# Low-rank products of the two directions of a pair on two halves of TensorE's array

**Trace summary.** One profiled execution on the slowest core, in us unless ns is written; L12 is line 12 of the kernel. 1 busy time (PEld: TensorE's weight loads), 2 busy tenths in 40 slices (PEclk: granted clock), 3 DMA queues, 4 the chain that ended last, 5 costly groups with the idle time before them and its releaser, 6 DMA issues.

```text
span 2065.3 us, 24689 instructions
## 1 busy us (share of the span) xinstructions
PE 1745.5 (85%) x8026; PEld 859.4 (42%) x8026; DVE 1315.0 (64%) x3384; ACT 632.1 (31%) x1490; POOL 1162.6 (56%) x1555
## 2 busy tenths in 40 slices
PE   7998999999998998998999877777777776877776
PEld 2544445787775743444444322222222222222222
DVE  1278873566654786655657666676666666766654
ACT  3245522355444342222322222223222222222221
POOL 2100001654453567766667777776777776777773
PEclk9999999999999999999999999999999999999999
DMA  7366645544438799999999999999999999999996
GB/s 255 96 204 212 211 157 141 133 116 106 111 99 297 268 368 409 405 404 405 406 405 410 409 410 409 409 409 401 409 409 409 409 409 383 396 409 410 409 409 249
DMA packets 282153, 659.64 MB, mean 319 GB/s; under 512 B 71248, under 2 KB 120496, under 8 KB 282032
## 3 DMA queue, kind: packets, MB, share of 16 engines
q0 software_dynamic: 150336, 552.67, 67.6%
q1 hardware_dynamic: 131696, 105.46, 17.2%
HBM read 635.49 MB, written 22.54 MB: 319 GB/s over the span
## 4 chain that ended last, share of the span: by engine, by line
PE 36%; DMA 29%; POOL 14%; DVE 12%; issue 7%; ACT 2%; SPq 1%; DVEq 0%; POOLq 0%; ACTq 0%
DMA arena<-in_peer_v_dram,arena 24%; POOL arena L1588 13%; PE banks L1987 9%; PE banks L2694 4%; DMA arena<-in_peer_u_dram,arena 4%; PE banks L2008 3%; PE banks L1116 3%; PE banks L555 2%; PE banks L2598 2%; DVE arena L1927 2%; DVE arena L955 2%; PE banks L1092 1%; PE banks L1489 1%; PE banks L1069 1%; PE banks L1135 1%
## 5 line engine op out<-in xcount | busy, mean ns | idle before, releaser
L1987 PE MATMUL banks<-arena 128*128 128x512 f32 x1984 | 948.4, 608 | 247.9 <-DMA arena<-in_peer_v_dram,arena 229.8
L1927 DVE CUSTOM_DVE_ANT_0 arena<-arena,banks 128x1024 f32<-128x1024 f32 x512 | 623.6, 1220 | 398.3 <-DMA arena<-in_peer_u_dram,arena 398.2
L1987 PEld LDWEIGHTS banks<-arena 128*128 128x128 f32 x1984 | 347.3, 190 | 836.9 <-issue 469.9
L1588 POOL DMA_INDIRECT arena<-in_peer_v_dram,arena x504 | 472.3, 937 | 217.7 <-PE banks L1987 109.4
L1588 POOL DMA_INDIRECT arena<-in_peer_u_dram,arena x512 | 482.8, 943 | 185.3 <-issue 133.6
L1641 ACT ACTIVATE arena<-arena 128x128 f32<-128x128 f32 x496 | 190.3, 400 | 696.2 <-PE banks L1987 695.5
L1116 PE MATMUL banks<-arena 64*64 64x64 f32 (+1 forms) x2688 | 106.9, 229 | 8.6 <-DVE arena L979 3.6
L2598 PE MATMUL banks<-arena 128*128 128x512 f32 x224 | 109.2, 594 | 0.7 <-ACT arena L2256 0.7
L1116 PEld LDWEIGHTS banks<-arena 64*64 64x64 f32 x2688 | 94.3, 135 | 18.6 <-DVE arena L979 4.6
L2694 PE MATMUL banks<-arena 128*128 128x512 f32 x192 | 85.9, 604 | 1.3 <-issue 1.3
L2008 PE MATMUL banks<-arena 128*128 128x384 f32 x256 | 85.5, 485 | 0.8 <-ACT arena L1351 0.8
(11 more groups left out here) (326 smaller groups left out, 2103.3 us busy)
## 6 DMA issues: line engine op xcount, KB each, us to landing
arena<-in_w_mod_dram SPq DMA_DIRECT2D x18, 1024.0 KB, 7.1
arena<-in_peer_wq_dram SPq DMA_DIRECT2D x16, 1024.0 KB, 12.5
arena<-in_w_in_dram SPq DMA_DIRECT2D x27, 512.0 KB, 8.1
arena<-in_peer_u_dram,arena POOLq DMA_INDIRECT x512, 16.6
arena<-in_peer_v_dram,arena POOLq DMA_INDIRECT x512, 16.6
arena<-in_w_mod_dram SPq DMA_DIRECT2D x3, 2048.0 KB, 11.2
bk_scratch<-arena POOLq DMA_DIRECT2D x8, 768.0 KB, 4.3
kr_scratch<-arena POOLq DMA_DIRECT2D x8, 768.0 KB, 6.0
```

The lines of the kernel that those rows point to most:

```text
L1588: pool.indirect_dma_start(ring[:, j % RING, :], None, table, bass.IndirectOffsetOnAxis(ap=idx[:, hi % 4, j:j + 1].bitcast(U32), axis=0)).t ...
L1927: nc.vector.tensor_tensor_reduce(u_ring[:, j % RING, :], u_ring[:, j % RING, :], h2cur, 1.0, 0.0, ALU.mult, ALU.add, acts[:, h % 2, j:j + ...
L1987: m = nc.tensor.matmul(PO[h][:, :], diag[:, j % 4], v_ring[:, j % RING, 512 * h:512 * h + 512], start=hp == 0 and j == 0, stop=hp == HEADS ...
```

**Old kernel.**

| what | value |
| --- | --- |
| median of 3 runs | 2071.07 us (2066.93 to 2074.58) |
| the profiled execution, its span | 2066.91 us, 2065.3 us |
| mean granted TensorE clock | 0.991 of full speed |
| busy: PE, DVE, ACT, POOL | 1745.5, 1315.0, 632.1, 1162.6 us |
| L2618, one record of a low-rank product, 128x512 | 590 / 592 / 1199 ns (least, median, most), 32 records |
| TensorE's idle time before L2618 | 12.1 us until ScalarE's L2278 |

**Computes.**

```python
# 512 latent tokens behind 256 context tokens, 8 heads of 64, d = 0 forward, 1 backward
(xb, xc_gate, xc, r, k, v, g_lo, wf_lo, wb_lo, af_lo, ab_lo) = jnp.split(h @ w_in, COL_SPLITS, axis=-1)
r, k, v = _token_shift(r, ...), _token_shift(k, ...), _token_shift(v, ...)
kk = k_h * k_k
kk = kk * lax.rsqrt(jnp.sum(kk * kk, axis=-1, keepdims=True) + 1e-12)
for d, (lo_w, lo_a, s0) in enumerate(((wf_lo, af_lo, s0_fwd), (wb_lo, ab_lo, s0_bwd))):
    logw = -jax.nn.softplus(-(decay_w0[d] + jnp.tanh(lo_w) @ decay_w2[d])) - 0.5
    decay = heads(jnp.exp(-jnp.exp(logw)))
    a = heads(jax.nn.sigmoid(iclr_a0[d] + lo_a @ iclr_a2[d]))
    k_d = k_h * (1 + (a - 1) * k_a_h)
    s_fin, y_d = _wkv_scan(s0, r_h, decay, k_d, v_h, kk, a, reverse=(d == 1))
```

**Patch.** A low-rank product now takes 64 rows of the array for each direction, the forward one in rows 0 to 63 and the backward one in rows 64 to 127, issued one after the other into banks of their own: the decay in banks 5 and 6 (forward) and 3 and 4 (backward), the rate in 5 and 6 and in 0 and 1. The backward products move from behind the sums of squares to the forward ones; ScalarE's backward sigmoids move ahead likewise, and the counts of the semaphores follow. Banks 3 and 4 are also those of the v projection (`project(2, 3, 4, ...)`), banks 0 and 1 those of the k projection.

```diff
+    LOW_RANK_BANKS = [[(5, 6), (5, 6)], [(3, 4), (0, 1)]]
...
-                act.wait_ge(aux_products, 7 * p + [[1, 2], [4, 6]][d][which])
+                act.wait_ge(aux_products, 7 * p + [[1, 3], [2, 4]][d][which])
 
                 if which == 0 and (d or not first):
                     act.wait_ge(decay_sums, 2 * p + d)
...
-                bx, bc = (0, 1) if (d, which) == (1, 0) else (5, 6)
+                bx, bc = LOW_RANK_BANKS[d][which]
...
                 move_row(2 * p - 1)
+            aux(1, 0)
             aux(0, 1)
+            aux(1, 1)
...
             move_row(2 * p)
-            aux(1, 0)
             factors(0)
             move_parts(p, 1)
...
-            aux(1, 1)
             factors(1)
...
-        def low_rank(d, which, bx=5, bc=6):
+        def low_rank(which):
 
             src = [lo_w, lo_a][which]
-            nc.tensor.matmul(psum[bx][:, 0:T], lora[:, d, which, :], src[:, TC:TT], start=True, stop=True)
-            nc.tensor.matmul(psum[bc][:, 0:TC], lora[:, d, which, :], src[:, 0:TC], start=True, stop=True).then_inc(aux_products, 1)
+            for d, rows in enumerate((LOW, HIGH)):
+                nc.tensor.matmul(psum[LOW_RANK_BANKS[d][which][0]][:, 0:T], lora[rows, d, which, :], src[rows, TC:TT], start=True, stop=True)
+            for d, rows in enumerate((LOW, HIGH)):
+                nc.tensor.matmul(psum[LOW_RANK_BANKS[d][which][1]][:, 0:TC], lora[rows, d, which, :], src[rows, 0:TC], start=True,
+                                 stop=True).then_inc(aux_products, 1)
...
             if not first:
-                pe.wait_ge(aux_evacuated, 6 * p)
-            low_rank(0, 0)
+                pe.wait_ge(aux_evacuated, 6 * p - 1)
+            low_rank(0)
...
+            parts_of_row(p, 0, first)
             pe.wait_ge(aux_evacuated, 6 * p + 1)
-            low_rank(0, 1)
-            parts_of_row(p, 0, first)
+            pe.wait_ge(projections_evacuated, 3 * p + 4)
+            low_rank(1)
+            pe.wait_ge(aux_evacuated, 6 * p + 2)
             project(2, 3, 4, 16 * p + 32)
             sum_of_parts(2 * p)
-            pe.wait_ge(aux_evacuated, 6 * p + 2)
+            pe.wait_ge(aux_evacuated, 6 * p + 3)
             pe.wait_ge(kk_ready, p + 1)
...
-            pe.wait_ge(projections_evacuated, 3 * p + 4)
-            low_rank(1, 0, 0, 1)
             parts_of_row(p, 1, False)
...
-            pe.wait_ge(aux_evacuated, 6 * p + 3)
-            low_rank(1, 1)
```

More of the change, by code:

```diff
@@ L2312, in pair @@
             nc.scalar.activation(vraw[:, CO:CO + TC], psum[4][:, 0:TC], ACT.Identity).then_inc(projections_evacuated, 1)
-            act.wait_ge(aux_products, 7 * p + 3)
+            act.wait_ge(aux_products, 7 * p + 5)
             nc.scalar.activation(t2[:, TC:TT], psum[5][:, 0:T], ACT.Sqrt, bias=eps[:, 1:2])
@@ L2326, in pair @@
             nc.scalar.activation(VSb[DH:P, :, 0:DH], v_c[DH:P], ACT.Identity).then_inc(vs_ready, 1)
-            act.wait_ge(aux_products, 7 * p + 5)
+            act.wait_ge(aux_products, 7 * p + 6)
             nc.scalar.activation(gate[:, p, :], psum[2][:, 0:T], ACT.Identity).then_inc(aux_evacuated, 1)
-            aux(1, 1)
             factors(1)
@@ L2429, in cumulate @@
             def cumulate(d):
-                dve.wait_ge(aux_evacuated, 6 * p + [1, 4][d])
+                dve.wait_ge(aux_evacuated, 6 * p + 1 + d)
                 if d or not first:
@@ L2445, in products @@
                 dve.wait_ge(decay_factors, 2 * p + d + 1)
-                dve.wait_ge(aux_evacuated, 6 * p + [2, 6][d])
+                dve.wait_ge(aux_evacuated, 6 * p + 3 + d)
                 if not first:
@@ L2477, in pair @@
             shift(vraw, XO, T, v_sh, TC, C0_V, MP_V, MN_V).then_inc(shifted, 1)
-            dve.wait_ge(aux_evacuated, 6 * p + 3)
+            dve.wait_ge(aux_evacuated, 6 * p + 5)
             link(nc.vector.reciprocal(t2, t2))
@@ L2486, in pair @@
             cumulate(1)
-            dve.wait_ge(aux_evacuated, 6 * p + 6)
+            dve.wait_ge(aux_evacuated, 6 * p + 4)
             nc.vector.tensor_copy(bias4, par[:, p + 1, W0_F:W0_F + 4]).then_inc(pair_biases, 1)
@@ L2680, in _ @@
         pe.wait_ge(projections_evacuated, 3 * PAIRS + 3)
-        pe.wait_ge(aux_evacuated, 6 * PAIRS - 1)
+        pe.wait_ge(aux_evacuated, 6 * PAIRS)
         credit(pe, stage3_vector_done, 2)
```

**After the run.** The kernel now needs 1.8% more time.

| | before | after |
| --- | --- | --- |
| median | 2070.14 us, 8 runs (2066.93 to 2074.58) | 2107.92 us, 8 runs (2105.85 to 2108.61) |
| ratio | 1 | 1.018, 95% interval 1.0169 to 1.0192 |
| the profiled execution, its span | 2066.91 us, 2065.3 us | 2113.49 us, 2111.6 us |
| mean granted TensorE clock | 0.991 | 0.976 |
| conv products begin, in the profile | 265.11 us | 302.56 us |

The kernel is slower by 37.8 us.

A forecast was written before the change was run, and what follows sets the result against it. The prediction took VectorE to bound the kernel from the second pair on. Three pairs losing 9.9 us each, 29.7 us, were added as 30 to 2071 us, giving 2101 us, between 2092 and 2108.

The forecast's parts named there:

- VectorE sets the pace from the second pair on: Pairs 2 to 4: VectorE's instructions lie nearly back to back, and the change removes no link from its chain of waits.
- The wait of 9.9 us a pair, three times: Ahead of the third projection: the backward sigmoid waits for VectorE's subtraction, so v's shift begins 9.9 us later in three pairs.
- takes the same 10.4: Third projection: starting at 158.8 us instead of 146.32, it was to last 10.4 us as before and end at 169.2.
- the sum of 29.7: Whole loop: three pairs losing 9.9 us each, 29.7 us in total.
- In the first pair it loses nothing: First pair: VectorE's subtraction is done before the third projection's turn, so no time is lost.
- the other side that the prediction weighed: First and last pair: wait hidden, only shorter low-rank products count, some 5 us, for 2066 us; within 0.5% had chance 0.05.
- The low-rank products lie in TensorE's slack: Low-rank products on TensorE: those that the change may overlap fall in its idle time, off the VectorE chain; no size given.

**Why the prediction was right, and which term was too small.**

**The cause is a wait that the new order exported from one engine to two others.** It cost 12 to 13 us in each of three pairs. There is one buffer for both directions' decay. Moved ahead, ScalarE's backward sigmoid had to wait for VectorE's forward sums, and in the new order and banks the projection of v could not start until that sigmoid was done. With a second decay buffer and all else as changed, the kernel took 2069.3 us (ratio to before 0.9994, interval 0.9985 to 1.0004) instead of 2107.9: within that interval, the whole loss is gone.

**VectorE sets the pace from the second pair on: right.** A pair took 48.05 us before, VectorE busy in 42.9 of them, and the lateness of v was added to it nearly whole: in the second pair VectorE waited 11.90 us for v, and the pair took 11.97 us longer. This is also why the change could gain so little: with the wait taken away and the overlap kept, the pair takes 48.0 us again.

**The wait of 9.9 us a pair, three times: right in place and size, at the upper clock.** The prediction let the third projection (v) start when VectorE's subtraction and one sigmoid were over, and added its 10.4 us and an eviction. (It says that this projection now writes banks 3 and 4; it did so before too. New is that the backward decay product lies in them first.) With TensorE kept busy during the wait by matmuls that serve nothing else, a pair took 58.02 us, 9.97 more than before.

**The term that was mis-sized: "takes the same 10.4".** Behind 10 to 11.5 us of idleness TensorE's granted clock was 0.50, and the three projections took 12.42, 13.12 and 13.48 us from their first step to the next product, where they took 10.42 before. That is 7.8 us that the sum of 29.7 lacked. With TensorE kept busy the projection took 10.42 us again and the conv products began 7.77 us earlier; the kernel took 2099.7 us (median of four runs, one of them at 2110.7). The prediction gave no part of its range to the clock, and the measured 2107.9 us lies just under the upper end of 2092 to 2108: that it still fell inside is luck. The Trainium skill, in "TensorE: Matmul & The Clock Gate", section "Part 1: The HAM clock gate", says that the throttled clock is the default and that activity releases it. The trace agrees, with 0.73 on average over the idle stretch and 0.50 behind it.

**"In the first pair it loses nothing": nearly right.** It lost 0.50 us. In the profiles the second pair begins 0.94 us earlier than before, but 1.44 us of lead were there ahead of the first low-rank product, where the profile of before had run some matmuls at a granted clock of 0.50. Before, only the two forward products stood ahead of the v projection (1.30 and 1.38 us to the next start); now each takes the backward one along (1.49 us). So the other side that the prediction weighed, some 5 us gained from shorter products in the first and last pair, did not come: the chain of waits had not run through the backward products before. The account in the profiles: ahead of the first low-rank product -1.44, the first pair from there +0.50, pairs 2 and 3 +24.63, the last pair up to its reciprocal +13.05, from there to the conv products +0.71; 37.45 us in all, or 38.9 from the first changed product on. The medians differ by 37.8.

**"The low-rank products lie in TensorE's slack": right.** Over all rows instead of halves, in the new order, the kernel took 2105.5 us, still 1.0171 of before (1.0154 to 1.0188). The halves do overlap, 1.49 us against 2.69 for the two directions; in the new order only the first pair waits for them, 2.08 us less than with all rows. The Trainium skill says that different tiles can work in parallel ("TensorEngine Tiling (Array Packing)", section "Key Properties"). The trace agrees, with these times. The Trainium skill says in the same page's "Gotcha 1: PSUM Pressure" that row tiles write to different banks and cannot use one at the same time. No run here puts both directions into one bank, so none tests it; here the decay's two more banks were 3 and 4, which the v projection uses.

**What stays open:** how much of the delay the shared banks alone would cost. With v in banks 0 and 1 the projection did not wait, yet the kernel took 2092.2 us, since ScalarE evicted v behind its sigmoids and the rate products moved as well. Nor did any run keep the halves with ScalarE's old order.

**What to carry to other kernels.**

Before a product or its eviction is moved ahead in an engine's fixed order, list everything that its consumer waits for, one-buffer outputs included, and ask who waits next for the banks it holds: here a wait that cost nothing late in the pair stopped three engines early in it. If the overlap is wanted, buy the second buffer with it (here that only brought the time back to that of before). And when a new wait leaves TensorE idle, price the work behind the wait at the clock that comes after idleness, from rows that show such a start.

**What the runs showed of the hardware.**

Two f32 products over 64 rows each, issued one after the other into different banks, ran nearly fully side by side: both directions' 512-column products took 0.97 us to the next start, against 1.82 us over all rows, and the 256-column ones 0.52 against 0.87. One record over 64 rows took no less time than one over 128 (medians 688 and 592 ns at 512 columns); the gain is that the records overlap.

Behind the idle stretches the granted clock stayed at the lower level well into the projection: until about 162.1 us after a start at 157.84 in the second pair, and past 283.8 us after a start at 278.58 in the fourth:

```profile
278.58:283.80 5.22, 5.22 (x8) 0.50 0.00 0
283.80:292.00 8.20, 8.20 (x25) 0.94 0.00 0
```
